# A new order of loads and work in the opening of a fused two-block kernel

### What does this kernel compute?

```python
def first_block(x, positions, norm_mix, w_in, ...):
    ...
    for l in range(DEPTH):                      # DEPTH = 2
        h = rms_norm(x, norm_mix[l])            # x / rms(x) * norm_mix
        proj = h @ w_in[l]
        dq, dk, dv, sq, sk, sv, gate_logits = jnp.split(proj, splits, axis=-1)
        ...
        y_a = dilated_attention(dq, dk, dv) @ w_proj_a[l]
        y_b = stick_breaking_attention(...) @ w_proj_b[l]
        gates = jax.nn.sigmoid(gate_logits + b_gate[l])
        mixed = gates[..., :D_MODEL] * y_a + gates[..., D_MODEL:] * y_b
        x = x + mixed @ w_out[l]
        h = rms_norm(x, norm_ffn[l])
        x = x + conv_ffn(h, w_up[l], conv_w[l], conv_b[l], w_down[l])
    return rms_norm(x, norm_final)

def reference(x, ...):
    return second_block(first_block(x, ...), ...)
```

### What was edited?

The load queue now brings the first norm's factors, then quarter 0 of x, chunks 0 and 1 of slab 0, quarter 1, chunks 2 and 3, and so on; then slab 1 in two halves. The other parameters are loaded behind slab 2, the positions and the large constants. TensorE turns two chunks of x ahead and multiplies chunks of slab 0 two behind. ScalarE makes `xg_full` and `xg_hi` by pairs, splits slab 1 in two halves, then makes all squares, then waits for the other parameters. VectorE makes `xg_lo` two chunks behind its copies, subtracts slab 1's low part, adds all squares, and then subtracts slab 2's. `split_count` counts one more split from slab 1 on.

```diff
+def split_count(n):
+    return n - RAWS + 2
...
-            load_x(0)
-            eng.dma_start(par, params_d).then_inc(S["load_params"], 16)
-            for n in range(1, 4):
-                load_x(n)
-            s = plan.slabs[0]
-            for name, chunks in (("load_half", slice(0, KD // 2)), ("slab_in0", slice(KD // 2, KD))):
...
+            eng.dma_start(par[:, 0:KD], params_d[:, 0:KD]).then_inc(S["load_x0"], 16)
+            for n in range(4):
+                load_x(n)
+                load_chunks(plan.slabs[0], slice(2 * n, 2 * n + 2), f"load_x{n}" if n else "slab_in0")
+            load_chunks(plan.slabs[1], slice(0, KD // 2), "load_half")
+            load_chunks(plan.slabs[1], slice(KD // 2, KD), "slab_in1")
+            for s in plan.slabs[2:]:
...
                     eng.dma_start(cst[:, EARLY:], consts_d[:, EARLY:]).then_inc(S["load_rest"], 16)
+                    eng.dma_start(par[:, KD:], params_d[:, KD:]).then_inc(S["load_params"], 16)
...
-                first, rest = range(0, KD - 3), range(KD - 3, KD)
+                cut = KD // 2 if s.n == RAWS else KD - 3
+                first, rest = range(0, cut), range(cut, KD)
...
-                name = "load_half" if k < KD // 2 else "slab_in0"
+                name, value = (f"load_x{k // 2}", 32) if k > 1 else ("slab_in0", 16)
...
-            for k in range(KD):
-                raw_chunk(plan.slabs[0], k, (0, 1))
+            for m in range(KD + 2):
+                if m < KD:
+                    turn_in(m)
+                if m >= 2 and m % 2 == 1:
+                    raw_chunk(plan.slabs[0], m - 3, (0, 1))
+                    raw_chunk(plan.slabs[0], m - 2, (0, 1))
...
             act.preload_act_table_set(LOGEXP)
+            if q.due("load_x0", 32):
+                act.wait_ge(S["load_x0"], 32)
+            for m in range(0, KD, 2):
+                for i in (m, m + 1):
+                    if q.due("x_tile", i + 1):
+                        act.wait_ge(S["x_tile"], i + 1)
+                    f(tl(xg_full, i), tl(xt, i), ACT.Copy, scale=col("norm_mix0", i))\
+                        .then_inc(S["xg_full"], q.one("xg_full"))
+                for i in (m, m + 1):
+                    act.wait_ge(S["xg_full"], i + 1)
+                    f(tl(xg_hi, i), tl(xg_full, i), ACT.Copy).then_inc(S["xg_hi"], 1)
...
+            split_part(plan.slabs[RAWS], slice(0, KD // 2)).then_inc(S["split_hi"], 1)
...
+            split_part(plan.slabs[RAWS], slice(KD // 2, KD)).then_inc(S["split_hi"], 1)
+            for m in range(KD):
+                if m >= 4:
+                    act.wait_ge(S["sq_added"], max(m - 4, 1))
+                first_square(m)
             if q.due("load_params", 16):
                 act.wait_ge(S["load_params"], 16)
-            for m in range(4):
-                first_square(m)
-            split(1)
-            for m in range(4, KD):
...
             split(2)
...
+            for m in range(KD + 2):
+                if m < KD:
...
+                    v.tensor_copy(tl(xt, m), turned(m)).then_inc(S["x_tile"], 1)
+                if m >= 2:
+                    dve.wait_ge(S["xg_hi"], q.next("xg_hi"))
+                    v.tensor_tensor(tl(xg_lo, m - 2), ...).then_inc(S["xg_lo"], 1)
+            split(1)
+            for m in range(1, KD):
+                add_square(m)
+            split(2)
             if q.due("load_params", 16):
                 dve.wait_ge(S["load_params"], 16)
```

More of the change, by code:

```diff
@@ L632, in load_x, with load_chunks @@
                               w["x"][0].rearrange("(b p) d -> p b d", p=P)[:, :, cols]).then_inc(S[f"load_x{n}"], 16)
-            load_x(0)
-            eng.dma_start(par, params_d).then_inc(S["load_params"], 16)
-            for n in range(1, 4):
-                load_x(n)
-            s = plan.slabs[0]
-            for name, chunks in (("load_half", slice(0, KD // 2)), ("slab_in0", slice(KD // 2, KD))):
+            def load_chunks(s, chunks, name):
                 eng.dma_start(by_chunk(raw, s)[:, chunks, :], s.src.rearrange("(k p) c -> p k c", p=P)[:, chunks, :])\
                     .then_inc(S[name], 16)
-            for s in plan.slabs[1:]:
+            eng.dma_start(par[:, 0:KD], params_d[:, 0:KD]).then_inc(S["load_x0"], 16)
[5 more added lines that the diff above has]
+            for s in plan.slabs[2:]:
                 if s.n >= SLOTS:
@@ L716, in high_tile @@
                                 pe.wait_ge(S[name], value)
-                if q.due("split_hi", s.n + 1 - RAWS):
-                    pe.wait_ge(S["split_hi"], s.n + 1 - RAWS)
+                split = split_count(s.n) - (s.n == RAWS and chunks[-1] < KD // 2)
+                if q.due("split_hi", split):
+                    pe.wait_ge(S["split_hi"], split)
                 hi = by_chunk(w_hi, s)
@@ L809, in raw_chunk @@
             def raw_chunk(s, k, tiles):
-                name = "load_half" if k < KD // 2 else "slab_in0"
-                if q.due(name, 16):
-                    pe.wait_ge(S[name], 16)
+                name, value = (f"load_x{k // 2}", 32) if k > 1 else ("slab_in0", 16)
+                if q.due(name, value):
+                    pe.wait_ge(S[name], value)
                 if q.due("xg_full", k + 1):
@@ L821, in raw_chunk, with turn_in @@
                         mm.then_inc(S["main_tile"], 1)
-            for m in range(KD):
-                if q.due(f"load_x{m // 2}", 16):
-                    pe.wait_ge(S[f"load_x{m // 2}"], 16)
+            def turn_in(m):
+                if q.due(f"load_x{m // 2}", 32):
+                    pe.wait_ge(S[f"load_x{m // 2}"], 32)
                 if q.due("x_tile", m - 3):
@@ L1393, in first_square, with split_part @@
                 f(tl(sq, m % 4), tl(xt, m), ACT.Square).then_inc(S["square"], 1)
+            def split_part(s, chunks):
+                return f(by_chunk(w_hi, s)[:, chunks, :], by_chunk(raw, s)[:, chunks, :], ACT.Copy)
             act.preload_act_table_set(LOGEXP)
+            if q.due("load_x0", 32):
[9 more added lines that the diff above has]
+                    f(tl(xg_hi, i), tl(xg_full, i), ACT.Copy).then_inc(S["xg_hi"], 1)
+            if q.due("load_half", 16):
+                act.wait_ge(S["load_half"], 16)
+            split_part(plan.slabs[RAWS], slice(0, KD // 2)).then_inc(S["split_hi"], 1)
+            if q.due("slab_in1", 16):
+                act.wait_ge(S["slab_in1"], 16)
+            split_part(plan.slabs[RAWS], slice(KD // 2, KD)).then_inc(S["split_hi"], 1)
[3 more added lines that the diff above has]
+                first_square(m)
             if q.due("load_params", 16):
                 act.wait_ge(S["load_params"], 16)
[L1398 to L1404, removed]
-            for m in range(4):
-                first_square(m)
-            split(1)
-            for m in range(4, KD):
-                act.wait_ge(S["sq_added"], max(m - 4, 1))
-                first_square(m)
             q.next("x_tile", KD)
@@ L1851, in split @@
                 s = plan.slabs[n]
-                if q.due("split_hi", n + 1 - RAWS):
-                    dve.wait_ge(S["split_hi"], n + 1 - RAWS)
+                if q.due("split_hi", split_count(n)):
+                    dve.wait_ge(S["split_hi"], split_count(n))
                 if s.halved:
@@ L1973, in add_square @@
                 v.tensor_tensor(SUMS[0], tl(sq, 0) if m == 1 else SUMS[0], tl(sq, m % 4), ALU.add).then_inc(S["sq_added"], 1)
+            for m in range(KD + 2):
+                if m < KD:
+                    if q.due("x_turned", m + 1):
+                        dve.wait_ge(S["x_turned"], m + 1)
+                    v.tensor_copy(tl(xt, m), turned(m)).then_inc(S["x_tile"], 1)
+                if m >= 2:
+                    dve.wait_ge(S["xg_hi"], q.next("xg_hi"))
+                    v.tensor_tensor(tl(xg_lo, m - 2), tl(xg_full, m - 2), tl(xg_hi, m - 2).bitcast(F32), ALU.subtract)\
+                        .then_inc(S["xg_lo"], 1)
+            split(1)
+            for m in range(1, KD):
+                add_square(m)
+            split(2)
             if q.due("load_params", 16):
                 dve.wait_ge(S["load_params"], 16)
[L1977 to L1989, removed]
             v.memset(zero_col, 0.0).then_inc(S["dve_step"], q.one("dve_step"))
@@ L2612, in split @@
                     if s.low[0] == "pool_lo":
-                        if q.due("split_hi", s.n + 1 - RAWS):
-                            pool.wait_ge(S["split_hi"], s.n + 1 - RAWS)
+                        if q.due("split_hi", split_count(s.n)):
+                            pool.wait_ge(S["split_hi"], split_count(s.n))
                         g.tensor_tensor(part(w_lo, s), part(raw, s), part(w_hi, s).bitcast(F32), ALU.subtract)\
```

### What does the profiler show before the change?

The page is one execution under the profiler, slowest core; times in us unless marked ns, Lnnn a source line. Parts: engine busy times, 40 slices in busy tenths (PEclk is TensorE's granted clock), DMA queues, the critical chain, the costliest instruction groups (busy, mean ns, idle before and its releaser), DMA issues.

```text
span 1051.3 us, 20017 instructions
## 1 busy us (share of the span) xinstructions
PE 1038.7 (99%) x8398; PEld 984.1 (94%) x8398; DVE 719.9 (68%) x1217; ACT 574.1 (55%) x791; POOL 287.2 (27%) x179
## 2 busy tenths in 40 slices
PE   8999999999999999999999999999999999999997
PEld 7999998999999899999999989998999999899996
DVE  5762248787688775322788967877888789666663
ACT  6454466655355644445765544556658875343443
POOL 0376675100000137666740000013400035001120
PEclk9999999999999999999999999999999999999999
DMA  9644454465763664344455566456432157664841
GB/s 308 202 158 154 157 166 161 161 215 159 228 200 126 208 224 164 124 158 140 156 186 189 173 225 215 133 152 220 122 114 89 61 181 230 191 210 131 261 160 40
DMA packets 169705, 180.11 MB, mean 171 GB/s; under 512 B 4240, under 2 KB 166416, under 8 KB 169488
## 3 DMA queue, kind: packets, MB, share of 16 engines
q1 hardware_dynamic: 169616, 178.84, 52.8%
HBM read 177.78 MB, written 1.05 MB: 170 GB/s over the span
## 4 chain that ended last, share of the span: by engine, by line
PE 84%; DVE 8%; ACT 4%; POOL 2%; issue 1%; DMA 1%; SPq 0%; POOLq 0%; ACTq 0%; DVEq 0%
PE psum L679 83%; DVE sb_w_lo L1861 3%; POOL sb_w_lo L2615 1%; ACT sb_scratch L1329 1%; ACT sb_w_hi L1329 1%; DVE psum L1845 1%; DVE sb_xg_lo L1845 1%; POOL sb_scratch L2655 1%; DVE sb_scratch L1845 1%; DMA sb_raw<-in_w_in 1%; PE psum L906 1%; DVE sb_xt L1879 0%; DVE sb_xt L1877 0%; ACT L1329 0%; DVE sb_hid_both L1936 0%
## 5 line engine op out<-in xcount | busy, mean ns | idle before, releaser
L1329 ACT ACTIVATE sb_w_hi<-sb_raw 128x2048 fp32r<-128x2048 f32 (+3 forms) x185 | 318.7, 1727 | 162.0 <-PE psum L679 98.6
L679 PE MATMUL psum<-sb_xg_hi,sb_w_hi 128*128 128x256 f32 x1656 | 401.8, 283 | 0.4 <-DVE psum L1845 0.3
L679 PE MATMUL psum<-sb_xg_lo,sb_w_hi 128*128 128x256 f32 x1656 | 396.7, 279 | 0.0
L1861 DVE TENSOR_TENSOR sb_w_lo<-sb_raw,sb_w_hi 128x2048 fp32r<-128x2048 f32 (+3 forms) x150 | 305.9, 2042 | 104.4 <-ACT sb_w_hi L1329 103.3
L679 PEld LDWEIGHTS psum<-sb_xg_hi,sb_w_hi 128*128 128x128 f32 x1656 | 310.2, 187 | 3.7 <-issue 0.9
L679 PEld LDWEIGHTS psum<-sb_xg_lo,sb_w_hi 128*128 128x128 f32 x1656 | 310.7, 188 | 0.3
L679 PE MATMUL psum<-sb_xg_hi,sb_w_lo 128*128 128x256 f32 x1656 | 228.4, 280 | 1.0 <-DVE sb_w_lo L1861 0.9
L679 PE MATMUL psum<-sb_hid_both,sb_w_hi 128*128 128x512 f32 (+1 forms) x912 | 210.4, 364 | 0.7 <-DVE sb_hid_both L1936 0.4
L679 PEld LDWEIGHTS psum<-sb_xg_hi,sb_w_lo 128*128 128x128 f32 x1656 | 207.9, 187 | 2.0 <-DVE sb_w_lo L1861 1.4
L2615 POOL TENSOR_TENSOR sb_w_lo<-sb_raw,sb_w_hi 128x2048 fp32r<-128x2048 f32 (+1 forms) x34 | 156.0, 4594 | 107.3 <-ACT sb_w_hi L1329 97.9
L679 PEld LDWEIGHTS psum<-sb_hid_both,sb_w_hi 128*128 128x128 f32 x912 | 148.7, 188 | 22.2 <-DVE sb_hid_both L1936 1.2
(11 more groups left out here) (172 smaller groups left out, 988.4 us busy)
## 6 DMA issues: line engine op xcount, KB each, us to landing
sb_raw<-in_w_in SPq DMA_DIRECT2D x51, 1024.0 KB, 5.2
sb_raw<-in_w_up SPq DMA_DIRECT2D x44, 1024.0 KB, 5.1
sb_raw<-in_w_ff SPq DMA_DIRECT2D x21, 1024.0 KB, 5.6
sb_raw<-in_w_down SPq DMA_DIRECT2D x16, 768.0 KB, 4.9
sb_raw<-in_w_down SPq DMA_DIRECT2D x16, 640.0 KB, 4.4
sb_raw<-in_w_out SPq DMA_DIRECT2D x8, 1024.0 KB, 5.2
sb_raw<-in_w_ff SPq DMA_DIRECT2D x8, 768.0 KB, 4.6
sb_raw<-in_w_ff SPq DMA_DIRECT2D x8, 640.0 KB, 4.5
```

Source lines behind the costliest of these rows:

```text
L679: return nc.tensor.matmul(ps, lhsT, rhs, start=start, stop=stop, skip_group_check=True)
L1329: return nc.scalar.activation(out_, in_, func, **kw)
L1861: v.tensor_tensor(part(w_lo, s), part(raw, s), part(w_hi, s).bitcast(F32), ALU.subtract)\
```

### What were the times without the change?

| what | value |
|---|---|
| median of 3 runs | 1056.63 us (1054.83 to 1057.34) |
| profiled execution, own time | 1053.14 us |
| its span | 1051.3 us |
| PE (TensorE) busy | 1038.7 us, 99% of the span |
| VectorE, ScalarE, GpSimd busy | 68%, 55%, 27% |
| granted TensorE clock | 0.999 of full speed |
| load queue | 178.84 MB, 52.8% of the engines' time |

### What was expected?

TensorE was taken to bound the opening from 10.27 us on. 1.3 us won, less 1.1 us or a little more in overlapping waits, left about 0.2 us off 1056.63 us: 1056.3 us, range 1054.2 to 1058.2 us.

### Faster or slower?

Change in run time: +0.2%.

The changed kernel takes 1056.47 us (median of 20 runs, 1054.87 to 1059.49), the kernel before 1054.25 us (20 runs, 1052.62 to 1057.34). The ratio is 1.002, with a 95% interval of 1.001 to 1.0029: slower by about 2.2 us.

The account below looks back on a forecast made before the run.

Parts of the forecast that it names:

- the price of VectorE's new order: Before the norm: slab 1's low part (2.29 us), then seven adds (about 3.5 us), so about 1.1 us of TensorE waiting returns.
- The gain of 1.3 us: In the opening, TensorE's waits for x (0.48 us) and the first slab (0.85 us) go; first slab done near 15.7 us.
- The late sum: At the first norm, the sum of squares is ready near 21.8 us; TensorE would want it at 20.7 us.
- The parameters: Loaded behind the large constants, landing near 20.8 us; the third slab's split is ready near 22.7 us, wanted near 21.9 us.
- The strongest slower way: VectorE, two microseconds late through the third slab's low part and norm, makes TensorE wait 3 to 4 us: 1060.2 us.

### Why was the prediction wrong?

The prediction was no change to speak of, 1056.3 us with 0.2 us won; measured was a loss of 0.2%, about 2.2 us (1054.25 to 1056.47 us). It lay within its 0.3%, but on the wrong side. That 1056.3 us is close to the measured 1056.47 us is luck: it was counted from 1056.63 us, the median of three runs of the kernel before, and twenty runs gave 1054.25 us. The step that failed is the price of VectorE's new order: the sum charged it with one wait of TensorE of about 1.1 us, taken to overlap with the wait for the parameters, and put VectorE's lateness behind that at nothing.

**The main cause.** The change makes VectorE's way to the norm longer, and that way, with little slack before, became what TensorE waits for at 65 us. In the kernel before, VectorE starts the variance at 23.14 us and TensorE runs on from 10.27 us to 70 us without a wait. In the profile of the changed kernel the variance starts 4.68 us late, TensorE's matmul behind the masked attention scores 4.43 us late. In the changed kernel and in six with parts of the change undone or cut, whatever TensorE did in the opening, this matmul was late by the lateness of the variance less 0.23 to 0.28 us: that is all the slack there was. (In two more, which turn all of x first, TensorE itself was later than that.) The lateness stays: in the changed kernel it is still 4.23 us near 749 us. The clearest case: with separate counts for chunks and x, earlier parameters and six adds of squares cut to one column, TensorE took the sum of squares 1.2 us earlier than before the change and still had to wait 1.56 us at the scores, 1.27 us late, as the variance was 1.50 us late. That kernel took 1.001 of the time before (1.0001 to 1.0019); the same cut in the kernel before gave 0.9997 (0.9987 to 1.0007). So the adds seem to cost time only once the change has made VectorE's chain the bound; with the full adds that kernel took 1.002 (1.001 to 1.0029), so the intervals of the two overlap and the step isn't clear of noise.

The traces show this chain; the times show it only in part. No run won back the whole loss, and one profile per kernel doesn't order the medians: with idle turns in TensorE's gap the matmul was 2.19 us late and the time 1.0032, in the change itself 4.43 us and 1.002.

**A part at the end.** Some 0.6 us of the loss arise far from the change: from the issue of the last two stores to the end of the span it is 3.08 us in both profiled kernels with the old opening, and 3.67 to 3.77 us in all nine with the new one. The diff doesn't touch that place, and the cause is open. In the profiled execution of the change, this and a wait of 0.63 us near 867 us, which the profile of the old opening with shorter adds has too (0.53 us), make up most of the way from 4.43 us at the scores to 5.7 us in the span.

**What lengthens VectorE's chain.** TensorE works in order, so the last quarter of x is turned behind raw matmuls: VectorE's last copy of x ends at 16.47 us in place of 10.10 us, with separate counts still at 13.77 us. Then the new order puts all seven adds behind slab 1's low part, and ScalarE's split of slab 2 behind all squares, which wait for those adds. With separate counts slab 1's low part started at 16.86 us, almost as before (16.71 us), and slab 2's split yet began at 21.59 us in place of 17.82 us, its last 0.59 us a wait for the parameters. With all turns of x first as well, that low part started 1.15 us earlier than before the change (15.56 us), and the split still stood until 20.89 us and the variance until 25.14 us. How the median loss divides between these was not settled: no run brought the variance on time at full clock.

**The gain of 1.3 us.** The first slab was to be done 1.3 us earlier, as TensorE's two waits in the opening fall away. (The 15.7 us given for it is a slip: 10.27 + 7.17 us less 1.3 us is 16.1 us.) The mechanism was right, its size nearly so, but the change as written can't have it. With separate counts slab 1 started at 15.97 us, 1.12 us before 17.09 us. In the change itself it started at 18.66 us, since a quarter of x and its chunk pair share one semaphore and the turn waits for both: 2.34 us idle, which the prediction did not read out of the diff though the wait for 32 stands there. The Trainium skill, "DMA: Bandwidth & Descriptors", section "Why a DMA increments its semaphore by 16 and not by 1", says that with several DMAs in flight on one semaphore an intermediate value doesn't tell which bytes have landed, and advises a semaphore for each slot in flight. That is said of correctness; the price in time is this trace's: with its own count the second quarter was turned at 6.92 us (7.43 to 7.63 us in the three other kernels that have such counts and keep the alternation), with the shared one at 8.89 us. Yet this is not the main cause: the kernel with separate counts took 1.0022 (1.0013 to 1.003).

**The clock.** The prediction gave no term to it. Behind the 2.34 us of idle time the granted clock was 0.50 (1.2 GHz) from 10 to 13 us, and eight raw matmuls took 3.25 us; with ten idle turns in the gap they took 1.89 us and slab 1 started at 16.42 us (one profile each). The Trainium skill, "TensorE: Matmul & The Clock Gate", section "What's actually happening", says that "the default state is throttled, and activity releases the throttle"; the trace agrees. But the kernel with idle turns took 1.0032 (1.002 to 1.0044), so a full clock in the opening gave nothing back that can be measured; VectorE's chain was the bound there too.

**The late sum.** A wait of TensorE of about 1.1 us for the sum of squares was forecast; it was 1.69 us. The mistake is that it was taken for the whole price of VectorE's new order. With the old order of squares and adds the wait fell to 0.25 us and the time stayed at 1.0029 (1.0018 to 1.004).

**The parameters.** They were forecast near 20.8 us and to hold the split of slab 2. They were issued at 12.41 us and took 9.0 us, but in the changed kernel's profile the split stood behind the squares until 23.60 us, so they held nothing; with separate counts they cost 0.59 us. Loaded ahead of slab 2 they changed little: 1.002 (1.001 to 1.0029).

**The strongest slower way.** This was the mechanism that came: VectorE late through the third slab's low part and the norm, then TensorE waiting. The prediction priced it at 3 to 4 us and took it for unlikely, with VectorE about 2 us late, and no row had been read for the slack behind it. In the changed kernel's profile VectorE was 4.68 us late, with separate counts 2.69 us. The chain that ended last shows only the bound, and not how near the next one is.

### What carries over to other kernels?

When TensorE is busy almost all the time, ask how much slack each other engine's chain has at the next place where TensorE takes its result; moving work of the vector engines behind other work costs all that goes beyond this slack, even when TensorE shows no wait near the change. Before matmuls are interleaved with turns that feed those engines, look which of the two starts the longer chain. Things that are needed at different times should be counted on different semaphores.

### What was not expected of the hardware?

- Loading x in pieces between weights can cost clock: with the turns first and the parameters ahead of slab 2, TensorE stood for 0.49, 1.53 and 0.79 us, the granted clock was 0.50 from 11 to 14 us, and 32 raw matmuls took 9.65 us in place of 7.17 us. Stretches of that kernel (core row: us, busy of PE, PEld, DVE, ACT and POOL, clock, DMA share, GB/s):

```profile
11.00:14.00 3.00, 3.00 (x10) 2.55 (x10) 2.17 (x7) 2.84 (x8) 0.00 (x0) 0.50 1.09 367
14.00:17.00 3.00, 3.00 (x8) 2.35 (x8) 1.56 (x2) 2.81 (x6) 0.00 (x0) 0.53 1.14 365
17.00:20.00 3.00, 3.00 (x15) 2.66 (x14) 2.58 (x6) 1.70 (x5) 0.00 (x0) 1.00 0.88 359
```

- A clock of 1.00 in the first rows of a trace is no proof. In the kernel with separate counts and the old order of squares, the clock column says 1.00 from 8 to 11.5 us, but the raw matmuls there take 634 ns, where the kernel with separate counts alone has a median of 380 ns. Durations are the safer reading.
- An add cut from 256 columns to one still took about 0.25 us (six in 1.48 us) in place of 0.51 us (six in 3.07 us).
